# Softplus buffers in the raw slots of later output weights, and the first output column tile summed within the last two head pairs

### What does this kernel compute?

```python
q = split_heads(h @ w_q[b])
o = stick_breaking_attention(q, k_sh, v_sh)   # 16 heads of 64
x = x + merge_heads(o) @ w_o[b]               # 1024 x 1024
...
z = q @ k.T * scale
log_beta = log_sigmoid(z)
log_keep = where(causal, log_beta - z, 0)     # -softplus(z)
log_after = cumsum(log_keep, reverse=True) - log_keep
a = where(causal, exp(log_beta + log_after), 0)
o = a @ v
```

### What was edited?

The two softplus buffers move: `sp_a` to the raw slot of output weights 1 (it was that of weights 3), the parts of `sp_b` to the raw slots of output weights 2 and 3 (they were in the `w_hi` and `w_lo` slots that output weights 0 take). Output weights 0 are now split behind head pair 4. The load of output weights 1 waits until the first sums of the last pair are done (`c_done` 22), those of weights 2 and 3 for its last sums (`c_done` 24); before, only weights 3 waited, for `c_done` 22. The first column tile is summed in PSUM bank 7 in place of bank 0: k = 0 to 5 in pair 6, k = 6 in pair 7, k = 7 after the last pair.

```diff
-        o_sq, o_so = (S_Q % RING) * SUB * 4, ((S_O + 3) % RING) * SUB * 4
-        sp_a = [at("sp_a_hi", [P, 768], F32R, o_raw + o_so), at("sp_a_lo", [P, 768], F32R, o_raw + o_so + 768 * 4)]
-        sp_b = [at("sp_b_hi", [P, 1792], F32R, o_hi + o_sq), at("sp_b_lo", [P, 1792], F32R, o_lo + o_sq)]
+        o_so = [o_raw + ((S_O + j) % RING) * SUB * 4 for j in range(4)]
+        sp_a = [at("sp_a_hi", [P, 768], F32R, o_so[1]), at("sp_a_lo", [P, 768], F32R, o_so[1] + 768 * 4)]
+        sp_b = [at("sp_b_hi", [P, 1792], F32R, o_so[2]), at("sp_b_lo", [P, 1792], F32R, o_so[3])]
...
-                    if s0 + j == S_O + 3:
-                        sp.wait_ge(c_done, 3 * (NH // 2) - 2)
+                    if s0 + j > S_O:
+                        sp.wait_ge(c_done, 3 * (NH // 2) - (2 if s0 + j == S_O + 1 else 0))
...
                 weights(p, 2)
+                if p == NH // 2 - 4:
+                    split_hi(act, S_O)
             o_round(NH // 2 - 1)
-            for j in range(4):
+            for j in range(1, 4):
                 split_hi(act, S_O + j)
...
                     softplus(p + 1, 0)
+                if p == NH // 2 - 4:
+                    split_lo(dve, S_O)
             o_minus(NH // 2 - 1)
-            for j in range(4):
+            for j in range(1, 4):
                 split_lo(dve, S_O + j)
             for d in range(DT):
                 column_done(dve, S_O + d // 2, d % 2)
-                dve.tensor_tensor(xT[:, d, :], xT[:, d, :], psum[:, d % 4, :], ALU.add).then_inc(o_added, 1)
+                dve.tensor_tensor(xT[:, d, :], xT[:, d, :], psum[:, d % 4 if d else 7, :], ALU.add).then_inc(o_added, 1)
...
+                        if s0 == S_O and n == n0:
+                            o_first(DT - 1, DT).then_inc(half_done, 1)
+                            continue
                         for k in range(DT):
...
+            def o_first(k0, k1):
+
+                if k0 == 0:
+                    pe.wait_ge(lo_ready, S_O + 1)
+                    pe.wait_ge(proj_kept, 4 * DT)
+                for k in range(k0, k1):
+                    pe.wait_ge(o_lo_ready, k + 1)
+                    i = product(pe, psum[:, 7, :], *w_tile(S_O, k, 0), oT_hi[:, k, :], oT_lo[:, k, :], k == 0, k == DT - 1)
+                return i
+
...
                 if p + 2 < DT:
                     q_part(p + 2, 0)
+                elif p == DT - 2:
+                    o_first(0, 3)
...
                 if p + 2 < DT:
                     q_part(p + 2, 1)
+                elif p == DT - 2:
+                    o_first(3, 6)
+                else:
+                    o_first(6, 7)
                 sums_rest(p)
...
-            pe.wait_ge(o_lo_ready, DT)
-
```

### What did one profiled run look like?

The page is one execution under the profiler, slowest core; times in us unless marked ns, Lnnn a source line. Parts: engine busy times, 40 slices in busy tenths (PEclk is TensorE's granted clock), DMA queues, the critical chain, the costliest instruction groups (busy, mean ns, idle before and its releaser), DMA issues.

```text
span 2013.2 us, 30318 instructions
## 1 busy us (share of the span) xinstructions
PE 1906.6 (95%) x11321; PEld 1669.8 (83%) x11321; DVE 1302.5 (65%) x1320; ACT 1093.8 (54%) x1230; POOL 156.6 (8%) x158
## 2 busy tenths in 40 slices
PE   6899999979899796999999999999999999999993
PEld 5688888858767585999999999989999989999982
DVE  6433323451445505888867888867888777898775
ACT  5322222332456514666666676666766567676563
POOL 1000000000000000101100111110111101011102
PEclk8999999999999897999999999999999999999997
DMA  6122322335100004889989888889888889999896
GB/s 210 63 74 94 125 84 79 110 93 178 42 1 1 21 1 157 279 308 310 305 290 322 311 308 304 295 306 331 304 309 309 284 300 323 311 307 305 298 305 221
DMA packets 242988, 431.74 MB, mean 214 GB/s; under 512 B 13728, under 2 KB 64976, under 8 KB 242832
## 3 DMA queue, kind: packets, MB, share of 16 engines
q1 hardware_dynamic: 237216, 415.22, 61.0%
q0 software_dynamic: 4544, 15.21, 2.1%
q10 hardware_dynamic: 1136, 0.06, 0.0%
HBM read 421.78 MB, written 12.78 MB: 216 GB/s over the span
## 4 chain that ended last, share of the span: by engine, by line
PE 91%; DVE 4%; ACT 2%; DMA 1%; issue 1%; POOL 0%; SPq 0%; POOLq 0%; ACTq 0%; DVEq 0%
PE psum L1742 24%; PE psum L1743 9%; PE psum L317 8%; PE psum L318 8%; PE psum L319 8%; PE psum L1761 8%; PE psum L1763 8%; PE psum L1762 8%; PE psum L1609 2%; PE psum L1576 1%; PE psum L1736 1%; PE psum L1537 1%; PE psum L1539 1%; PE psum L1538 1%; DVE tmp L1017 1%
## 5 line engine op out<-in xcount | busy, mean ns | idle before, releaser
L1163 DVE TENSOR_TENSOR mw_lo<-mw_raw,mw_hi 128x1024 fp32r<-128x1024 f32 x675 | 846.4, 1290 | 132.1 <-ACT mw_hi L799 126.0
L799 ACT ACTIVATE mw_hi<-mw_raw 128x1024 fp32r<-128x1024 f32 x675 | 691.8, 1055 | 215.9 <-DMA mw_raw<-in_moe_out_dram 115.2
L1742 PE MATMUL psum<-x_sel,mw_hi 128*128 128x288 f32 x1792 | 446.5, 340 | 4.2 <-DVE mw_lo L1163 3.1
L1743 PE MATMUL psum<-x_sel,mw_lo 128*128 128x144 f32 x1792 | 412.3, 230 | 0.0
L1742 PEld LDWEIGHTS psum<-x_sel,mw_hi 128*128 128x128 f32 x1792 | 338.0, 189 | 9.4 <-DVE mw_lo L1163 3.3
L1743 PEld LDWEIGHTS psum<-x_sel,mw_lo 128*128 128x128 f32 x1792 | 343.6, 192 | 2.3
L1742 PE MATMUL psum<-hid,mw_hi 128*128 128x288 f32 x896 | 230.6, 346 | 0.0
L317 PE MATMUL psum<-hT_hi,w_hi 128*128 128x512 f32 x496 | 198.7, 401 | 19.5 <-DVE hT_lo L1023 19.4
L1743 PE MATMUL psum<-hid,mw_lo 128*128 128x144 f32 x896 | 208.1, 232 | 0.0
L312 DVE TENSOR_TENSOR w_lo<-raw,w_hi 128x2048 fp32r<-128x2048 f32 x55 | 125.5, 2288 | 112.6 <-ACT w_hi L307 112.6
L318 PE MATMUL psum<-hT_lo,w_hi 128*128 128x512 f32 x496 | 195.5, 394 | 0.0
(11 more groups left out here) (266 smaller groups left out, 2505.0 us busy)
## 6 DMA issues: line engine op xcount, KB each, us to landing
mw_raw<-in_moe_in_dram SPq DMA_DIRECT2D x448, 512.0 KB, 5.1
mw_raw<-in_moe_out_dram SPq DMA_DIRECT2D x224, 512.0 KB, 5.9
raw<-in_ffn_in_dram SPq DMA_DIRECT2D x22, 1024.0 KB, 5.2
raw<-in_w_kv_dram SPq DMA_DIRECT2D x8, 1024.0 KB, 5.5
raw<-in_ffn_out_dram SPq DMA_DIRECT2D x8, 768.0 KB, 4.9
raw<-in_ffn_out_dram SPq DMA_DIRECT2D x8, 640.0 KB, 4.2
raw<-in_w_q_dram SPq DMA_DIRECT2D x4, 1024.0 KB, 5.2
raw<-in_w_o_dram SPq DMA_DIRECT2D x4, 1024.0 KB, 5.3
```

The source lines that it names most:

```text
L799: act.activation(mw_hi[:, off % MR, :], mw_raw[:, off % MR, :], ACT.Copy).then_inc(m_hi, 1)
L1163: dve.tensor_tensor(mw_lo[:, off % MR, :], mw_raw[:, off % MR, :], mw_hi[:, off % MR, :].bitcast(F32), ALU.subtract).then_inc(m_lo, 1)
L1742: pe.matmul(both, whi, x, start=start_, stop=False, skip_group_check=True)
L1743: return pe.matmul(o[:, 0:NW], wlo, x[:, 0, :], start=False, stop=stop_, skip_group_check=True)
```

### What were the times without the change?

| quantity | value |
|---|---|
| time, median of 3 runs | 2013.52 us (2011.58 to 2015.99) |
| the profiled execution's own time | 2014.81 us |
| its span in the trace | 2013.2 us |
| TensorE busy | 1906.6 us, 95% of the span |
| VectorE, ScalarE busy | 65%, 54% |
| granted TensorE clock, 608 to 651 us | 1.00 |
| 651 to 664, 664 to 677, 677 to 690 us | 0.95, 0.92, 0.74 |
| 690 to 704, 704 to 773 us | 0.76, 0.89 |
| start to start of 512-column matmuls | 0.22 us near 669 us, 0.43 us from 694 us |
| one 1 MB load of output weights, issue to landing | 5.3 us |
| last load of output weights issued | 675.91 us |
| VectorE idle before the softplus of pair 6, unit 1 (660.42 us) | 6.60 us |

### What happened to the run time?

About level: a run takes 0.21% less time than it did.

| kernel | median | runs | ratio to the kernel before, 95% interval |
|---|---|---|---|
| before | 2013.74 us (2009.60 to 2016.67) | 20 | |
| changed | 2010.03 us (2003.42 to 2013.47) | 20 | 0.9979 [0.9971, 0.9987] |

The change made the kernel 3.7 us (0.2%) faster. The forecast was 2006.5 us, 2002.5 to 2010.5. The time lies in the range, but the gain is about half of the one forecast.

A forecast was written before the change was run, and what follows sets the result against it. TensorE was taken to bound nearly everywhere except around attention's end (TensorE, ScalarE, VectorE). Gain about 8 us, less at most about 1.5 for pair 6, plus about half a microsecond of clock: net 7, so 2006.5 us, from 2002.5 to 2010.5.

The forecast's parts named there:

- The split of the first output weights is free in head pair 4: Head pair 4: ScalarE's 1.9 us fits its 2.58 us wait, VectorE's 2.3 us its gap of over 6 us.
- Eighteen products lengthen pair 6 by at most 1.5 us, and the clock wins half a microsecond back: Pair 6: 18 more products cost at most about 1.5 us; steadier work wins back about half a microsecond of clock.
- The three products in pair 7 fall before a wait for VectorE and are free: Pair 7: three early products of the first tile run before a wait for VectorE, at no cost.
- The loads of weights 2 and 3 land near 692 and 695 us, the last split ends near 699, the addition of tile 0 near 700: After attention: loads starting near 687 land near 692 and 695; VectorE adds tile 0 behind all splits, near 700.
- The second column tile ends near 700.5 us, as the clock needs as long as before to recover, and before it ended at 708.58: Output projection: clock recovers about 8 us after the restart, tile ends near 700.5 against 708.58; gain about 8 us.
- So the addition comes just when TensorE wants it: After the second column tile: VectorE's addition of tile 0, near 700, comes just when TensorE wants it.
- a small risk that takes 2 us: Third and fourth weight loads: if they run one behind the other at 5.3 us each, 2 us are lost.
- The 21 early products are worth their time: Pairs 6 and 7 take 21 of the first tile's 24 products, leaving 3, about 1.3 us, at 690.65.
- The expert stage keeps what is gained: Expert stage, bound by TensorE: starts earlier by the net 7 us and keeps it.

### Why was the prediction right, and where it was off?

**The outcome.** Before the change TensorE stood still for 4.91 us after the last head pair, until the first output weights were split, and the clock fell in that wait: the 14 matmuls behind it started 0.43 us apart, up to 700.3 us. The change splits those weights during head pair 4 and lets the projection go on as soon as the last attention operand is there. TensorE pauses 1.51 us, the clock stays up, and only 27 of the first two column tiles' 48 matmuls are left. In the traces the second column tile ends at 697.45 us in place of 707.99. Of these 10.54 us (0.52 of them there before head pair 4, ahead of anything that the change moved), 3.14 are the sooner restart (691.05 for 694.19), and 7.40 the shorter run to the end of the tile: by estimate 21 x 0.227 = 4.8 us for the matmuls done early, and the rest for the clock. A kernel that keeps the early split and computes all of tile 0 after attention measured 0.9964 of the time before, where the full change measured 0.9974 on the same chip. The measured gain of the full change is only 3.7 us (0.9979 [0.9971, 0.9987]), and the main cause is that TensorE, once early, waits 3.09 us for VectorE's addition of tile 0. That addition was ready to run near 692 us, but stands in VectorE's stream behind the splits of weights 2 and 3, whose loads now start only at 687.4 us. With only this addition moved ahead of those two splits the wait was gone, and the kernel measured 0.9968 and 0.9929 on two chips, where the unedited change measured 0.9974 and 0.9964. That is 1 and 7 us less by the ratios (0.4 and 5.0 us by the medians), about 3 to 4 us as the mean of both; only the second is clear of noise.

- *The split of the first output weights is free in head pair 4.* Right: the step from one pair's scores to the next is 17.91 us before and after, and ScalarE still waits 0.78 us behind it.
- *Eighteen products lengthen pair 6 by at most 1.5 us, and the clock wins half a microsecond back.* Right, net: 15.94 us became 16.55 us, and the clock, 0.95 and 0.92 before, stayed at 1.00.
- *The three products in pair 7 fall before a wait for VectorE and are free.* Wrong. They ran at the low clock from 681.75 us, and the pair's last sums started behind them at 683.20 us. Before, those sums started at 681.92, behind a wait of 0.65 us for VectorE. Most of this came back within the pair, as the clock rose at 685.8 us in place of 686.4: the last attention operand was ready at 690.90 us, before at 690.65.
- *The loads of weights 2 and 3 land near 692 and 695 us, the last split ends near 699, the addition of tile 0 near 700.* Right to a microsecond: 692.7, 695.6, 699.9, 700.5.
- *The second column tile ends near 700.5 us, as the clock needs as long as before to recover, and before it ended at 708.58.* This term was mis-sized, and its reason did not hold. The tile ended at 697.45. The clock had no recovery to make: it was back before the last attention operand in both kernels, and before it fell again in the 4.91 us wait, which is gone. Two readings were off besides. Before, the clock came back 6.1 us after the restart (694.19 to 700.3), not 8; and the tile ended at 707.99, as 708.58 is the router's product behind its transposes.
- *So the addition comes just when TensorE wants it.* This is the step that failed. The addition came on time, but TensorE wanted it 3 us sooner. The forecast had named this meeting as a small risk that takes 2 us, and had not priced what a wait does to the clock: behind it the transposes and what follows took 4.18 us in place of 2.14, and the third tile 7.89 us in place of 5.55. Of the 10.54 us gained in the trace, 3.09 + 2.04 + 2.34 = 7.47 us went back, and 3.07 us stayed; 0.52 us of those were there before anything that the change moved.
- *The 21 early products are worth their time.* They were not, as the change stands: the kernel without them was no slower (0.9964 against 0.9974), since they only bring TensorE sooner to the wait. Whether they pay once the addition is moved was not run.
- *The expert stage keeps what is gained.* Nothing speaks against it: it is 1253.7 us from the router logits to the end before and 1254.8 us after. But three traces of the same changed kernel differ by 3.5 us there.

That the time lies in the forecast range is in part luck. The gain up to the end of the second tile was larger than forecast (10.5 us for 8), and 7.5 us went back that the sum did not hold.

VectorE's stream ran in its order here: the addition stood until 699.80 us though tile 0 was complete near 692. The Trainium skill, "TensorE: Matmul & The Clock Gate", section "Architectural detail: the array is 16× 32×32, not 1× 128×128", says that ScalarE and VectorE are "strict FIFO"; the trace agrees.

What stays open is the size of the clock's part. In three traces of the changed kernel the granted clock fell in or behind the wait; in two traces with the addition moved, and in one with the wait filled by 14 matmuls that nobody needs, it stayed at 1.00. But the kernel with the filled wait was no faster in time (0.9980 [0.9970, 0.9990] against 0.9974). So the 4.4 us (2.04 + 2.34) that the clock cost are read from traces alone and not confirmed by times. How much of the forecast's error in the time is the wait and how much the clock stays open. Nor is it explained why the moved addition brought 1 us on one chip and 7 us on the other.

### What carries over to other kernels?

When work is pulled ahead on the bottleneck engine, look up what it needs next and which stream delivers that: here one addition of 0.7 us stood behind two splits whose loads the same change had made late. Place such a short operation in its engine's stream by when its result is wanted, ahead of work that still waits for a transfer. Look too at what the clock did in the wait that a change removes, and whether it makes a new one. And measure each half of a double change alone: here the early split carried the gain, and the early products brought nothing measurable as long as the next step couldn't follow.

### What did the runs show of the hardware?

A wait of 3 us in the middle of dense matmuls was followed by half-clock matmuls in all three traces of the changed kernel: a granted clock of 0.52, 0.66 and 0.70 from 700 to 710 us, and 512-column matmuls starting 0.43 us apart in place of 0.23. Those are the lower level of 1.2 GHz and the upper of 2.4. In the kernel before, the wait of 4.91 us after attention was followed by 14 such matmuls, up to 700.3 us. A pause of 1.51 us at the same place was not: with it the clock stayed at 1.00. With the wait for the addition gone or filled the clock was 1.00 from 700 to 710 us in four traces (two with the addition moved, one without the early products, one with the wait filled).

In head pair 6 steadier work went with a steadier clock. Without other products there the granted clock was 0.95 and 0.92 from 651 to 664 and 664 to 677 us in one trace, and 0.99 and 0.75 in another; in all six traces with eighteen products there it was 1.00 and 1.00.

The Trainium skill, "TensorE: Matmul & The Clock Gate", section "Wait — 56ns, not 53.3ns?", gives 426.7 ns from start to start of 512-column matmuls at the lower level and 215.7 ns at the upper. The traces agree at the lower (0.43 us) and show a little more at the upper (0.23 us). Each matmul here also loads new weights; whether that is the reason wasn't tested.

Two loads of 1 MB issued together at 687.4 us had landed when ScalarE began to split them, 5.4 and 8.3 us later (692.7 and 695.6). A single one took 5.3 us.
